# A product of 1032 columns cut into 512, 512 and 8 instead of three times 344

## The chip, the core and the metric

One core of a Trainium2 chip runs one program. The metric is the device time of one execution in microseconds. The kernel before takes 1723.78 us, the median of 3 runs (1723.3 to 1725.53). Engines are named as in the profile: PE is TensorE (matrix products), PEld its weight loads, DVE VectorE, ACT ScalarE, POOL GpSimd, SP the engine that issues most DMAs.

## The reference

One inference step of a decoder layer with model width 1024, on 1024 prompt tokens and 8 sample tokens together. The part around the change is the last one before the final norm:

```python
x = x + (jax.nn.gelu(up_a) * up_b) @ w_down
x = x + jax.nn.sigmoid(rms_norm(x, norm_ple) @ w_ple_gate) * (p[i] @ w_ple)
y = rms_norm(x, norm_final)
```

`p[i] @ w_ple` has an inner width of 256 and 1024 outputs; it is called the embedding product here. `rms_norm(x) @ w_ple_gate` has an inner width of 1024; it is called the gate product. All data are float32.

## The kernel before

Activations are kept transposed: 128 channels on the partitions, and along the free dimension all T = 1032 tokens, 1024 of the prompt and then 8 samples. A model-wide tensor is 8 such tiles (DT = 8). The program is written by hand engine by engine, with semaphores between them: `s_po` counts the products that PE has finished, `s_ev` the evictions from PSUM, `s_xo` the finished tiles of the residual XT.

[...] The loops of a product (`product`, line 1340, its matmul at 1353 in the profile) run over K tiles of 128, over the three pairs, and innermost over NCH = 3 pieces of TN = 344 columns, since 1032 = 3 x 344. [...] Two sets of three banks, 0 to 2 and 3 to 5, take turns by the number of the product (`set3`, line 323). Every matmul is preceded by its own load of a 128 x 128 weight tile, though the three pieces use the same one: PE has as many loads as matmuls.

`down_out` (line 1546) is the same with two K tiles and its own weight buffers. It serves the down projection of the ConvFFN with GH, GL, DHW and DLW, and, with PH, PL, PHW and PLW, the embedding product. The profile shows both at line 1556.

The last stage is written out at lines 1586 to 1618. PE makes the gate product of tile 0, transposes of the small state outputs, the sum of squares, and the embedding product of tile 0 (line 1608) in the midst of further transposes (`states_out`, lines 1594 and 1598), which ACT evicts from two PSUM banks in turn. Then, for each m from 1 to 7, it makes a gate product of 72 matmuls and an embedding product of 18. A product may begin when the one before the last has been evicted (`pe.wait_ge(s_ev, ...)`). After the last it transposes XT back (line 1628).

DVE follows in `ple` (line 1305): it multiplies the gate product by the inverse norm (TA, line 1308), waits for ACT's sigmoid (`s_sp`) and for the embedding product (`s_po`), multiplies the two (TB, line 1313), waits for its own eviction (`s_ev`) and adds TB to XT (line 1315). The eviction of line 1313 reads the three pieces of 344 as one view:

```python
tt(v3(TBf[:, :]), set3(n_p), v3(TA[:, :]), ALU.mult).then_inc(s_ev, 1)
```

Of the kernel before, what the change touches and what calls it, by code (L numbers as in the profile page):

```python
# [2 lines left out]

# [6 lines left out]
ALU = mybir.AluOpType  # L25
ACT = mybir.ActivationFunctionType

P = 128
D = 1024
SEQ = 1024  # L30
NB = 8
T = SEQ + NB
# [9 lines left out]
PT = PLE // P  # L42
# [43 lines left out]
N_PW0, N_G1 = N_P7 + 1, N_P7 + 2  # L86
# [49 lines left out]
def decoder_step(nc, a, out):  # L136
    ctx = ExitStack()
    with ctx:
        def sem(name):
            return ctx.enter_context(nc.semaphore(name))  # L140
# [9 lines left out]
        def at(name, shape, off, dt=F32):  # L150
            return nc.alloc_sbuf_tensor_at(name, shape, dt, offset=off)
# [24 lines left out]
        PH = at("PH", [P, PT * T], B0 + 4 * TB4, F32R)  # L176
        PL = at("PL", [P, PT * T], B0 + 6 * TB4, F32R)
# [23 lines left out]
        PHW = at("PHW", [P, 2 * D], C0 + 24576, F32R)  # L201
        PLW = at("PLW", [P, 2 * D], C0 + 16384, F32R)
# [20 lines left out]
        TA = at("TA", [P, T], T0)  # L223
        TBf = at("TB", [P, T], T0 + TB4)
# [20 lines left out]
        PS = ctx.enter_context(nc.psum_tensor("PS", [P, 8, 512], F32))  # L245
# [14 lines left out]
        s_po = sem("s_po")  # L260
        s_ev = sem("s_ev")
# [61 lines left out]
        def set3(n):  # L323

            s = n % 2
            return PS[:, 3 * s:3 * s + 3, 0:TN]
# [4 lines left out]
        def out_banks(t):  # L331

            b = (6, 0, 2, 4)[t % 4]
            return PS[0:P if t < DT else NB, b:b + 2, :]

        def v3(t):

            return t.rearrange("p (c n) -> p c n", n=TN)

        def tile(t, m):  # L340
            return t[:, bass.ts(m, T)]
# [568 lines left out]
        def _(dve):  # L910
            own = _Steps(dve, s_dv)
            link = own.link
            tt, ts_, stt = nc.vector.tensor_tensor, nc.vector.tensor_scalar, nc.vector.scalar_tensor_tensor
# [93 lines left out]
            r = A_POW  # L1007
# [42 lines left out]
            r = A_CHUNK  # L1050
# [24 lines left out]
            for two in range(2):  # L1075
                rows = slice(two * NS, two * NS + NS)
                last = nc.vector.tensor_copy(BBP[rows, :, :, two * HG:(two + 1) * HG], BB[rows, :, :, :])
# [83 lines left out]
            for q in range(CT):  # L1161
                n = N_P2 + 3 * q
# [21 lines left out]
            with dve.Fori(0, 4) as i:  # L1184
                for j in range(2):
                    n = N_P3 + 2 * j
# [15 lines left out]
            with dve.Fori(0, 4) as i:  # L1202
                own.enter(i, 2)
                for j in range(2):
                    n = N_P4 + 3 * j
                    m = i * 2 + j
# [13 lines left out]
            with dve.Fori(0, 4) as i:  # L1220
                for j in range(2):
                    n = N_P5 + j
                    m = i * 2 + j
# [81 lines left out]
            def ple(m, n_g, n_p, wg, wp):  # L1305

                dve.wait_ge(s_po, wg + 1)
                tt(v3(TA[:, :]), set3(n_g), v3(RS[:, :]), ALU.mult).then_inc(s_ev, 1)
                dve.wait_ge(s_sp, m + 1)
                dve.wait_ge(s_po, wp + 1)  # L1310
                if not isinstance(m, int) or m:
                    dve.wait_ge(s_xo, m)
                tt(v3(TBf[:, :]), set3(n_p), v3(TA[:, :]), ALU.mult).then_inc(s_ev, 1)
                dve.wait_ge(s_ev, wp + 1)
                tt(tile(XT, m), tile(XT, m), TBf[:, :], ALU.add).then_inc(s_xo, 1)

            ple(0, N_P7, N_PW0, N_P7, N_PW0)
            ple(1, N_G1, N_G1 + 1, N_G1, N_G1 + 1)
            with dve.Fori(0, 3) as i:
                for j in range(2):  # L1320
                    n = N_P7L + 2 * j
                    ple(i * 2 + (2 + j), n, n + 1, i * 4 + n, i * 4 + (n + 1))

            dve.wait_ge(s_gf, 16)
            for t in range(DT + 1):
                w = P if t < DT else NB
# [10 lines left out]
        def _(pe):  # L1337
            mm, tr = nc.tensor.matmul, nc.tensor.transpose

            def product(n, wait_n, slot_off, ks, xh, xl, ready=None, wh=WH, wl=WL):  # L1340


                if not isinstance(wait_n, int) or wait_n >= 2:
                    pe.wait_ge(s_ev, wait_n - 1)
                last = None
                for k in range(ks):
                    if ready is not None:
                        ready(k)
                    w = slice(slot_off + k * P, slot_off + (k + 1) * P)
                    for r, (ww, xx) in enumerate(((wh, xh), (wh, xl), (wl, xh))):  # L1350
                        for c in range(NCH):
                            cols = slice(k * T + c * TN, k * T + (c + 1) * TN)
                            last = mm(PS[:, 3 * (n % 2) + c, 0:TN], ww[:, w], xx[:, cols],  # L1353
                                      start=(k == 0 and r == 0), stop=(k == ks - 1 and r == 2))
                last.then_inc(s_po, 1)

            def group(g):
                pe.wait_ge(s_wl, g + 1)

            def misc(k):  # L1360
                if k >= 2:
                    pe.wait_ge(s_mf, k - 1)
                return bank(k)
# [16 lines left out]
            for t in range(DT + 1):  # L1380
                w = P if t < DT else NB
                if t in XSTEPS:
                    pe.wait_ge(s_x[XSTEPS.index(t)], 16)
                for half in range(2):
                    b = misc(M_X + 2 * t + half)
                    for m in range(4):
                        f = slice((4 * half + m) * P, (4 * half + m + 1) * P)
                        src = XN[:, t, f] if t < DT else XS[:, f]
                        last = tr(b[:, m * P:m * P + w], src, IDN[0:w, 0:w])
                    last.then_inc(s_md, 1)  # L1390
            pe.wait_ge(s_nat, 16 * (8 + 4 + 4))
            b = misc(M_VEC)
            tr(b[:, 0:NK1], VA1[:, :], IDN[0:NK1, 0:NK1])
            tr(b[:, NK1:NK1 + NK2], VA2[:, :], IDN[0:NK2, 0:NK2]).then_inc(s_md, 1)
            b = misc(M_CB)
            for t in range(CT + FT):
                last = tr(b[:, 16 * t:16 * (t + 1)], CBN[:, t * P:(t + 1) * P], IDN[0:16, 0:16])
            last.then_inc(s_md, 1)
            b = misc(M_S0)
            for c in range(2):  # L1400
                for j in range(NJ):
                    o = (c * NJ + j) * NB
                    last = tr(b[:, o:o + NB], S0N[:, c, j * P:(j + 1) * P], IDN[0:NB, 0:NB])
            last.then_inc(s_md, 1)
            for c in range(2):
                b = misc(M_CT + c)
                for e in range(4):
                    last = tr(b[:, e * P:(e + 1) * P], CN[:, c, e, :, :].rearrange("p two n -> p (two n)"), IDN[:, :])
# [28 lines left out]
            for s in range(8):  # L1437
                b = misc(M_W1 + s)
                for j in range(4):
                    c, jj = divmod(4 * s + j, NJ)  # L1440
                    last = tr(b[:, j * P:(j + 1) * P], W1T[:, c, jj, :], IDN[:, :])
# [42 lines left out]
            for q in range(CT):  # L1484
                for part in range(3):
                    g, n = G_P2 + 3 * q + part, N_P2 + 3 * q + part
# [23 lines left out]
            with pe.Fori(0, 4) as i:  # L1510
                for j in range(2):
                    n, g = N_P3 + 2 * j, G_P3 + 2 * j
# [8 lines left out]
            with pe.Fori(0, 3) as i:  # L1521
                for j in range(2):
                    n, g = N_P4 + 3 * j, G_P4 + 2 * j
                    glu(n, i * 6 + n, i * 4 + (g + 1))
                    gate(n + 3, i * 6 + (n + 3), i * 4 + (g + 2))
            n, g = N_P4 + 18, G_P4 + 12
# [14 lines left out]
            def down(n, wait_n, p):  # L1541
                pe.wait_ge(s_dl, p + 1)
                for m in range(DT):
                    down_out(n + m, wait_n + m, m, GH, GL, ready=None if m else lambda k: pe.wait_ge(s_gl, p * 2 + (2 + k)))

            def down_out(n, wait_n, m, xh, xl, wh=DHW, wl=DLW, ready=None):

                pe.wait_ge(s_ev, wait_n - 1)
                last = None
                for k in range(2):  # L1550
                    if ready is not None:
                        ready(k)
                    w = slice(k * D + m * P, k * D + (m + 1) * P)
                    for r, (ww, xx) in enumerate(((wh, xh), (wh, xl), (wl, xh))):
                        for c in range(NCH):
                            last = mm(PS[:, 3 * (n % 2) + c, 0:TN], ww[:, w], xx[:, k * T + c * TN:k * T + (c + 1) * TN],  # L1556
                                      start=(k == 0 and r == 0), stop=(k == 1 and r == 2))
                last.then_inc(s_po, 1)
# [46 lines left out]
                states_out(k)  # L1605
            rms_read(3)
            pe.wait_ge(s_dl, FP + 1)
            down_out(N_PW0, N_PW0, 0, PH, PL, PHW, PLW)
            for k in range(8, 15):
                states_out(k)  # L1610
            group(G_P7 + 1)
            product(N_G1, N_G1, D, DT, XH, XL)
            down_out(N_G1 + 1, N_G1 + 1, 1, PH, PL, PHW, PLW)
            for m in range(2, DT):
                n = N_P7L + 2 * (m - 2)
                group(G_P7 + m)
                product(n, n, (m % 2) * D, DT, XH, XL)
                down_out(n + 1, n + 1, m, PH, PL, PHW, PLW)

            pe.wait_ge(s_mf, M_OUT + 15)  # L1620
            for t in range(DT + 1):
                w = P if t < DT else NB
                if t:
                    pe.wait_ge(s_ev, max(N_P8, N_P8 + t - 3))
                for m in range(DT):
                    if t == 0:
                        pe.wait_ge(s_xo, m + 1)
                    last = tr(out_banks(t)[:, m // 4, (m % 4) * P:(m % 4 + 1) * P],
                              XT[:, m * T + t * P:m * T + t * P + w], IDN[:, :])
# [30 lines left out]
```

## Time and profile before

| | |
|---|---|
| median of 3 runs | 1723.78 us (1723.3 to 1725.53) |
| profiled execution, span from its first to its last instruction | 1725.2 us |
| PE busy, share of the span | 1614.2 us, 94% |
| DVE busy | 793.5 us, 46% |
| ACT, POOL busy | 409.0 and 397.9 us |
| mean granted TensorE clock | 0.952 |
| matmuls of the embedding product | 144, of 9980 on PE |

The profile gives of the profiled execution's time the span alone; it lies between the shortest and the longest of the runs.

The profile is of one execution. [...] Matmuls are pipelined, so the length of one record is more than its share of the time: the time of a matmul in a stream is read from start to start. "x18" merges 18 instructions in a row into one line, whose length goes from the first start to the last end. In square brackets stands the idle time of the engine before the line, and the engine and line that ended it. The chain that ended last is followed back from the last instruction, each step to what released it.

### The profile page before, as it was taken

What the parts mean: (1) busy time and instruction counts of PE and PEld (TensorE: products, weight loads), DVE (VectorE), ACT (ScalarE), POOL (GpSimd) and SP (SyncE); (2) the same over time, 40 slices, a digit from 0 to 9 for tenths busy, and PEclk for the clock granted to TensorE, in tenths of its full rate; (3) what the DMA queues carried; (4) which work ended last, traced back from release to release, by engine and by line L of the source; (5) the groups of instructions that cost most, each with busy time, mean ns of one, the idle gap of its engine ahead of it and who ended that gap; (6) DMA issues with size and microseconds to landing.
All of it is one profiled execution on the core that took longest, in us unless ns stands there. A gap on an engine that the chain in (4) does not pass through costs nothing.

```text
span 1725.2 us, 23935 instructions
## 1 busy us (share of the span) xinstructions
PE 1614.2 (94%) x9980; PEld 1576.4 (91%) x9980; DVE 793.5 (46%) x934; ACT 409.0 (24%) x443; POOL 397.9 (23%) x165
## 2 busy tenths in 40 slices
PE   5679889789999999999999999999999999989997
PEld 5578788689999999999999999999999999988997
DVE  5898674672222222222445335353453443536544
ACT  6202111113323332222312102112121121135213
POOL 3351110101222212344312213112122131135110
PEclk7789797798999999999999999999999999999999
DMA  7230411012231111233202102011021020110012
GB/s 182 104 74 26 77 49 50 24 39 75 72 99 41 45 49 49 74 98 110 73 13 73 49 24 73 30 43 61 12 73 49 24 73 12 61 50 14 26 31 111
DMA packets 149489, 99.77 MB, mean 58 GB/s; under 512 B 16928, under 2 KB 141516, under 8 KB 149374
## 3 DMA queue, kind: packets, MB, share of 16 engines
q1 hardware_dynamic: 139234, 90.53, 18.3%
q10 hardware_dynamic: 10208, 8.57, 1.7%
q8 instruction: 35, 0.57, 0.1%
q14 instruction: 12, 0.10, 0.0%
HBM read 84.82 MB, written 13.18 MB: 57 GB/s over the span
## 4 chain that ended last, share of the span: by engine, by line
PE 78%; DVE 16%; issue 2%; ACT 2%; DMA 2%; DVEq 0%; ACTq 0%; SPq 0%
PE PS L1353 62%; PE PS L1556 10%; PE PS L1477 2%; PE PS L1479 1%; DVE LAST L1237 1%; DVE S L1118 1%; DVE XL L957 1%; DMA XN<-in_x_prompt 1%; DVE XT L1257 1%; DVE ST L1116 1%; DVE TA L1235 1%; DVE TB L1155 1%; ACT TB L636 1%; DVE ST L1117 1%; DMA WST<-in_w_up 1%
## 5 line engine op out<-in xcount | busy, mean ns | idle before, releaser
L560 POOL TENSOR_TENSOR WL<-WST,WH 128x1024 fp32r<-128x1024 f32 x108 | 259.7, 2405 | 1196.5 <-ACT WH L636 1196.4
L1353 PE MATMUL PS<-XH,WH 128*128 128x344 f32 x2016 | 435.8, 325 | 27.2 <-DVE XL L957 23.0
L1353 PE MATMUL PS<-XL,WH 128*128 128x344 f32 x2016 | 432.5, 323 | 0.0
L1353 PE MATMUL PS<-XH,WL 128*128 128x344 f32 x2016 | 429.7, 322 | 0.0
L1353 PEld LDWEIGHTS PS<-XH,WH 128*128 128x128 f32 x2016 | 343.3, 191 | 31.3 <-DVE XL L957 23.0
L1353 PEld LDWEIGHTS PS<-XL,WH 128*128 128x128 f32 x2016 | 345.6, 191 | 0.0
L1353 PEld LDWEIGHTS PS<-XH,WL 128*128 128x128 f32 x2016 | 340.2, 190 | 0.0
L636 ACT ACTIVATE WH<-WST 128x1024 fp32r<-128x1024 f32 x108 | 110.3, 1021 | 289.0 <-PE PS L1353 261.3
L1257 DVE TENSOR_TENSOR XT<-PS,XT 128x1032 f32<-128x1032 f32 x88 | 107.2, 1228 | 90.6 <-PE PS L1556 90.6
L1556 PE MATMUL PS<-GH,DHW 128*128 128x344 f32 x528 | 114.6, 326 | 15.3 <-DVE XT L1257 10.9
L1556 PE MATMUL PS<-GL,DHW 128*128 128x344 f32 x528 | 112.5, 321 | 0.0
L1556 PE MATMUL PS<-GH,DLW 128*128 128x344 f32 x528 | 112.3, 321 | 0.0
L1556 PEld LDWEIGHTS PS<-GH,DHW 128*128 128x128 f32 x528 | 88.7, 190 | 19.0 <-DVE XT L1257 14.2
L636 ACT ACTIVATE GH<-TC 128x1032 fp32r<-128x1032 f32 x22 | 23.5, 1066 | 338.6 <-DVE TC L1249 338.6
L1025 DVE TENSOR_TENSOR TC<-PS,RS 128x1032 f32<-128x1032 f32 x26 | 32.0, 1232 | 138.9 <-PE PS L1353 138.7
L1556 PEld LDWEIGHTS PS<-GL,DHW 128*128 128x128 f32 x528 | 89.3, 190 | 0.0
L1556 PEld LDWEIGHTS PS<-GH,DLW 128*128 128x128 f32 x528 | 88.9, 190 | 0.0
L1235 DVE TENSOR_TENSOR TA<-PS,RS 128x1032 f32<-128x1032 f32 x22 | 27.1, 1232 | 133.7 <-PE PS L1353 133.7
L1477 PE MATMUL PS<-S,W 64*128 64x136 f32 x128 | 40.7, 471 | 30.3 <-DVE S L1145 24.9
L1477 PEld LDWEIGHTS PS<-S,W 64*128 64x128 f32 x128 | 30.5, 321 | 38.5 <-DVE S L1145 25.7
L571 POOL TENSOR_TENSOR RS<-RS,TC 128x1032 f32<-128x1032 f32 x16 | 41.6, 2600 | 63.9 <-ACT TC L636 63.9
L636 ACT ACTIVATE TB<-TA,KV 128x1032 f32<-128x1032 f32 x22 | 27.6, 1253 | 101.4 <-DVE LAST L1237 101.4
(255 smaller groups left out, 1788.1 us busy)
## 6 DMA issues: line engine op xcount, KB each, us to landing
WST<-in_w_up SPq DMA_DIRECT2D x44, 512.0 KB, 3.9
WST<-in_w_in SPq DMA_DIRECT2D x32, 512.0 KB, 4.1
DST<-in_w_down SPq DMA_DIRECT2D x11, 1024.0 KB, 5.0
xscr<-XT SPq DMA_DIRECT2D x1, 4128.0 KB, 14.7
WST<-in_w_o SPq DMA_DIRECT2D x8, 512.0 KB, 4.3
WST<-in_w_ple_gate SPq DMA_DIRECT2D x8, 512.0 KB, 3.7
out_y_prompt<-OUTT SPq DMA_DIRECT2D x8, 512.0 KB, 2.7
XN<-in_x_prompt ACTq DMA_DIRECT2D x3, 1024.0 KB, 13.0
```

The lines of the kernel that those rows point to most:

```text
L560: nc.gpsimd.tensor_tensor(WL[:, w], WST[:, slot, 0:tiles * P], WH[:, w].bitcast(F32), ALU.subtract).then_inc(s_wl, 1)
L571: nc.gpsimd.tensor_tensor(RS[:, :], RS[:, :], sq[:, :], ALU.add).then_inc(s_acc, 1)
L636: copy = lambda o, i, f=ACT.Copy, **k: nc.scalar.activation(o, i, f, **k)
L957: stt(tile(XL, m), xt, gain, tile(XH, m).bitcast(F32), ALU.mult, ALU.subtract).then_inc(s_xl, 1)
L1025: tt(v3(o), set3(n), v3(RS[:, :]), ALU.mult).then_inc(s_ev, 1)
L1116: tt(t1, src, w[0], ALU.mult)
L1117: link(tt(t2, src, w[1], ALU.mult))
L1235: tt(v3(TA[:, :]), set3(n), v3(RS[:, :]), ALU.mult).then_inc(s_ev, 1)
L1257: tt(xm, set3(n + m), xm, ALU.add).then_inc(s_ev, 1)
L1353: last = mm(PS[:, 3 * (n % 2) + c, 0:TN], ww[:, w], xx[:, cols], start=(k == 0 and r == 0), stop=(k == ks - 1 and r == 2))
L1477: mm(o, W2[rows, c, 4 * q + gl // 2, HG:HG + P], S[rows, c, gl // 2, 0:UC], start=(c == 0), stop=False)
L1556: last = mm(PS[:, 3 * (n % 2) + c, 0:TN], ww[:, w], xx[:, k * T + c * TN:k * T + (c + 1) * TN], start=(k == 0 and r == 0), stop=(k == 1 an ...
```

## The change

The embedding product gets a function of its own, `ple_out`, which is called in place of `down_out`. It takes the 1032 columns as 512, 512 and 8. The order of the work, the waits, the weight loads (one a matmul) and the number of matmuls stay. The eviction on DVE (line 1313) becomes two instructions, one over the two pieces of 512 and one over the 8; the second signals `s_ev`. Fifteen blank lines at the file's head are removed.

```diff
-                tt(v3(TBf[:, :]), set3(n_p), v3(TA[:, :]), ALU.mult).then_inc(s_ev, 1)
+                b = 3 * (n_p % 2)
+                halves = lambda t: t[:, 0:SEQ].rearrange("p (c n) -> p c n", n=512)
+                tt(halves(TBf), PS[:, b:b + 2, 0:512], halves(TA), ALU.mult)
+                tt(TBf[:, SEQ:T], PS[:, b + 2, 0:NB], TA[:, SEQ:T], ALU.mult).then_inc(s_ev, 1)
                 dve.wait_ge(s_ev, wp + 1)
                 tt(tile(XT, m), tile(XT, m), TBf[:, :], ALU.add).then_inc(s_xo, 1)
...
+            def ple_out(n, wait_n, m):
+
+                pe.wait_ge(s_ev, wait_n - 1)
+                last = None
+                for k in range(PT):
+                    w = slice(k * D + m * P, k * D + (m + 1) * P)
+                    for r, (ww, xx) in enumerate(((PHW, PH), (PHW, PL), (PLW, PH))):
+                        for c, (t0, t1) in enumerate(((0, 512), (512, SEQ), (SEQ, T))):
+                            last = mm(PS[:, 3 * (n % 2) + c, 0:t1 - t0], ww[:, w], xx[:, k * T + t0:k * T + t1],
+                                      start=(k == 0 and r == 0), stop=(k == 1 and r == 2))
+                last.then_inc(s_po, 1)
...
-            down_out(N_PW0, N_PW0, 0, PH, PL, PHW, PLW)
+            ple_out(N_PW0, N_PW0, 0)
...
-            down_out(N_G1 + 1, N_G1 + 1, 1, PH, PL, PHW, PLW)
+            ple_out(N_G1 + 1, N_G1 + 1, 1)
...
-                down_out(n + 1, n + 1, m, PH, PL, PHW, PLW)
+                ple_out(n + 1, n + 1, m)
```

## Rows read from the trace of the kernel before

**Rows 1.** The page, parts 1 and 4: engines' busy time, and the chain's shares.

```profile
PE 1614.2 (94%) x9980; PEld 1576.4 (91%) x9980; DVE 793.5 (46%) x934; ACT 409.0 (24%) x443; POOL 397.9 (23%) x165
...
PE 78%; DVE 16%; issue 2%; ACT 2%; DMA 2%; DVEq 0%; ACTq 0%; SPq 0%
```

**Rows 2.** Stretches: length, busy PE, PEld, DVE, ACT, POOL, clock, DMA share, GB/s.

```profile
1605.00:1704.00 99.00, 99.00 (x630) 99.00 (x629) 36.18 (x21) 15.74 (x15) 12.01 (x5) 1.00 0.08 21
1595.00:1605.00 10.00, 8.30 (x62) 6.00 (x60) 7.83 (x2) 6.43 (x12) 0.00 (x0) 1.00 0.20 52
```

**Rows 3.** The chain of waits, in order of time: start us, us, what.

```profile
1597.95 2.83 PE PS L1556 x18
...
1605.07 11.36 PE PS L1353 x72
1616.43 2.83 PE PS L1556 x18
...
1701.63 2.85 PE PS L1556 x18
1704.50 1.24 DVE TB L1313
```

**Rows 4.** The timeline of PE, 341 to 343 us: start us, us, instructions merged.

```profile
341.47 1.06 PE L1353 MATMUL PS<-XL,WH 128*128 128x344 f32 x3
342.33 1.02 PE L1353 MATMUL PS<-XH,WL 128*128 128x344 f32 x3
```

**Rows 5.** Two stretches, columns as in rows 2.

```profile
331.00:332.00 1.00, 1.00 (x5) 0.93 (x4) 0.00 (x0) 0.00 (x0) 0.00 (x0) 0.50 0.02 6
341.10:343.00 1.90, 1.90 (x8) 1.90 (x8) 0.04 (x1) 1.27 (x2) 0.00 (x0) 0.50 0.44 113
```

**Rows 6.** The timeline of the weight loads, embedding product of tile 1.

```profile
1616.11 0.50 PEld L1556 LDWEIGHTS PS<-PH,PHW 128*128 128x128 f32 x3
1616.58 0.50 PEld L1556 LDWEIGHTS PS<-PL,PHW 128*128 128x128 f32 x3
```

**Rows 7.** The timeline of the matmuls, same product.

```profile
1616.74 0.64 PE L1556 MATMUL PS<-PL,PHW 128*128 128x344 f32 x3
```

**Rows 8.** The timeline of the weight loads where a down product starts from idle.

```profile
1495.11 0.46 PEld L1556 LDWEIGHTS PS<-GH,DHW 128*128 128x128 f32 x3 [1.27 <-DVE XT L1257]
1495.53 0.51 PEld L1556 LDWEIGHTS PS<-GL,DHW 128*128 128x128 f32 x3
```

**Rows 9.** Instructions of single lines: duration ns min/median/max, first and last start, forms.

```profile
L1452 PEld LDWEIGHTS PS<-W,BBP x64: 106/110/110, 162.3 to 169.1; 128*32 128x32 f32 x64
...
L1556 PEld LDWEIGHTS PS<-PH,PHW x48: 187/188/192, 1597.7 to 1703.0; 128*128 128x128 f32 x48
...
L1373 PE MATMUL PS<-RS,ONES x18: 450/452/455, 76.1 to 1594.6; 128*128 128x344 f32 x18
...
L1421 PEld LDWEIGHTS PS<-IDN,AP x42: 135/196/219, 77.9 to 125.5; 16*128 16x128 f32 x42
...
L1477 PEld LDWEIGHTS PS<-S,W x128: 282/333/335, 197.9 to 399.1; 64*128 64x128 f32 x128
```

**Rows 10.** The timeline of PE, the first sum of squares (float32, not float32r).

```profile
76.12 1.90 PE L1373 MATMUL PS<-RS,ONES 128*128 128x344 f32 x6
```

**Rows 11.** The timeline of the weight loads, transposes of 16 columns.

```profile
77.95 1.31 PEld L1421 LDWEIGHTS PS<-IDN,AP 16*128 16x128 f32 x20 [0.48 <-issue]
```

**Rows 12.** The timeline of the weight loads, a state product (float32).

```profile
331.14 0.79 PEld L1477 LDWEIGHTS PS<-S,W 64*128 64x128 f32 x3
```

**Rows 13.** DVE instructions of single lines, columns as in rows 9.

```profile
L1313 DVE TENSOR_TENSOR TB<-PS,TA x8: 1231/1233/1234, 1608.1 to 1704.5; 128x1032 f32<-128x1032 f32 x8
...
L1285 DVE TENSOR_TENSOR PL<-PS,PH x1: 174/174/174, 1535.8 to 1535.8; 128x16 fp32r<-128x16 f32 x1
...
L1156 DVE SCALAR_TENSOR_TENSOR TB<-CB,KV,TB x22: 225/228/2120, 825.7 to 1540.5; 128x8 f32<-128x8 f32 x22
```

## The prediction

> **What bounds the kernel now.** I read the page first: PE is busy for 94% of the span, and the chain that ended last is 78% PE [rows 1]. Such a share is a mean over stages, so next come the stretches. In the last stage, where gate products and embedding products alternate, PE is busy for 99.00 us of 99.00 at a granted clock of 1.00, the 2.4 GHz level, with DVE at 36 us and ACT and POOL below 16 [rows 2]. The chain of waits says the same in order of time: from 1605.07 to 1704.48 it stays on PE, 72 matmuls of L1353 (a gate product) and 18 of L1556 (an embedding product) in turn, and nothing else stands in it [rows 3]. Whatever a matmul of this product gains or loses there moves the end by as much. The first embedding product, at 1597.95, stands in the chain too [rows 3]; the transposes after it feed ACT, which feeds PE, so this alternation only moves along.
>
> From the chain comes the price of a matmul: from the start at 1605.07 to the start at 1701.63 are 96.56 us, in which 7 x 72 + 6 x 18 = 612 matmuls ran, so 157.8 ns each. Three of them, one pass over the 1032 columns with one weight tile, are a trio of 473.4 ns.
>
> **What the 157.8 ns are made of.** At the half clock (0.50, 1.2 GHz) three such matmuls of 344 columns start 0.86 us before the next three [rows 4, 5], 286.7 ns each, which is 344/1.2: one column a cycle and nothing more. At 2.4 GHz the columns alone take 143.3 ns, so 14.5 ns are paid beside them. Each matmul has its own weight load. In steady state a load starts when the matmul before it starts: the second three loads begin at 1616.58, their matmuls at 1616.74, one slot later [rows 6, 7]. What a load itself takes shows where PE starts from idle: at 1495.11 the first three loads start 0.42 us before the next three, elsewhere 0.47 [rows 6, 8]. With two slots of 0.158 in it, the first load took 0.10 to 0.11 us. The records' lengths agree: 110 ns for 32 columns of weights, 188 for 128 [rows 9], 0.81 ns a column, 104 for 128. I take 106. Today it lies under 143 ns of columns.
>
> **The change, part by part.**
>
> Count: 8 tiles x 2 halves of K x 3 products = 48 trios. Each keeps three loads and three matmuls, so no instruction is added on PE, and the waits and counts are the same.
>
> The two matmuls of 512 columns: 213.3 ns of columns at 2.4 GHz. If the 14.5 ns are per matmul, 227.8 each. The lower end is an extra of 2.9 ns, from the float32 matmuls of 344 columns (two cycles a column: (1.90 - 0.45)/5 = 289.6 ns against 286.7) [rows 9, 10]: 216.2. The upper end is an extra in proportion to the columns: 157.8 x 512/344 = 234.9. I take 227.8, which is the operation's own extra and lies between the two.
>
> The matmul of 8 columns: 3.3 ns of columns. Its own load runs under the 512 columns before it. But the load of the next matmul starts only when the 8 columns do, and they hide 3 ns of it, so PE waits out that load: 106 ns from start to start. Ends: a slot of 61.8 ns, the nearest short matmul behind a load of 128 columns, a transpose of 16 columns ((1.31 - 0.135)/19) [rows 9, 11], and a slot of 157.8 as today. An extra for the hand-over can be at most 14 ns: at the half clock the loads of L1477, 128 columns or 213 ns, fit a slot of (0.79 - 0.333)/2 = 228 ns [rows 5, 9, 12]. So 106 to 120, and I take 106, from the rows nearest in operation and type.
>
> [...]
>
> Trio: 2 x 227.8 + 106 = 561.6, against 473.4: 88.2 ns more. Not every trio pays. The last of tile 0 is followed by transposes whose weights have 9 columns, and after the last of tile 7 the path goes to DVE; these two cost 2 x 227.8 + 17.8 = 473.4, no change. So 46 x 88.2 = 4.06 us.
>
> DVE: the product of the embedding with the gate (L1313) is one instruction of 1233 ns over 1032 columns [rows 13] and becomes one over 1024 and one over 8. Nearest rows for the small one: 174 ns for 16 columns out of PSUM, 228 for 8 in SBUF [rows 13]. In tiles 0 to 6 it is free, since DVE is busy for 36 us of the 99 [rows 2]. If that cover were gone it would cost 8 x 0.17. In tile 7 the eviction stands in the chain, at 1704.50 [rows 3], ahead of L1315 and the last transposes: 0.17 us, between 0 and 0.23. Queued behind it on DVE is only L1315, whose waiter is PE's last transpose.
>
> What is late next: ACT's WH waits for the embedding product and so comes 0.5 us later a tile, but its next use is a gate product more than 11 us away, and DMAs of that stage move 21 GB/s [rows 2]. Clearing blank lines shifts line numbers only.
>
> Sum: 4.06 + 0.17 = **4.2 us more**. The profiled execution's span is 1725.2 us, 0.08% above the median of 1723.78 and inside the runs' 1723.3 to 1725.53; I expect a span of 1729.4 and a median of 1728.0 (+0.24%). The measurement of this kernel can tell 0.2%, 3.4 us, from no change. With 216.2 and 106 the sum is 3.1 us, with 234.9 and 120.6 it is 5.6: the likeliest case's own range is 1726.9 to 1729.4.
>
> **The rivals.**
>
> The load is hidden anyway (not slower). If PE can hold the weights of two matmuls ahead, the 8 columns cost 3.3 + 14.5 = 17.8 ns and the trio 473.4, no change but DVE's 0.17: 1723.9. Below 17.8 ns for the 8 columns the change gains; with an extra of 2.9 everywhere it is 438.6 a trio, 1.7 us less, or 1722.3 with DVE. [...] Against it: in rows 6 and 7 no load starts more than one slot ahead. And 1032 columns take 430.0 ns at 2.4 GHz, so no split can gain more than 48 x 43.4 ns = 2.1 us, 0.12%. 6%.
>
> The short slot is 61.8 ns, as with the transposes: 517.4 a trio, 2.0 + 0.17 us, 1726.0. For it: their loads too have 128 columns [rows 9]. Against it: those records are 135 ns long, this type's 188 [rows 9]. 8%.
>
> The slot of today is set by the load and its hand-over, not by the columns, and 8 columns take the whole 157.8 ns. With 227.8 for the long ones 613.4 a trio, 6.4 + 0.17 us, 1730.4; with 216.2, 5.5 us. For it: the slots are not those of the columns. Against it: the 0.10 to 0.11 us at 1495 [rows 8] and the fit at the half clock. 8%.
>
> The clock falls in the embedding products, because the array idles for some 100 ns in each trio. At 1.2 GHz a trio is 2 x 426.7 + 213 = 1066 ns, 27 us more, 1751. For it: the stage at 331 us ran at 0.50 with PE in records all the time [rows 5]. Against it: the stretch from 1595 to 1605 kept 1.00 with PE busy for 8.30 of 10 us [rows 2]. 2%.
>
> That the change does nothing is excluded by the count: the same 48 trios are issued with other widths.
>
> **How the numbers follow.** The forecast has 74%, of which 68 lie above 0.2% and 6 below it (the 3.1 us end). Slower: 68 + 8 (whole slot) + 2 (clock) = 78%. Within 0.2%: 6 + 8 (61.8 ns) + 6 (hidden) = 20%. Faster has 2% for what no row shows, as the column count rules out this mechanism. The range goes from the short slot, 1725.9, to just above the whole slot, 1730.6; it leaves out the hidden load, the clock and the faster case, some 10%, and some ends of the others.
>
> **What would show it.** In the changed trace: matmuls of 512 columns 216 to 235 ns from start to start; the start after a matmul of 8 columns 106 to 120 ns behind it; an embedding product of 18 matmuls 3.4 us in the chain instead of 2.83; gate products still 11.36; clock 1.00; a second DVE instruction of about 0.17 us before L1315. The forecast is wrong if the 18 matmuls take 2.9 us or less, if the clock row falls, or if DVE or ACT enters the chain between 1605 and 1704 us.

## The result and the profile after

| | before | after |
|---|---|---|
| median of 17 runs each, taken side by side | 1726.84 us (1723.13 to 1729.36) | 1730.82 us (1724.84 to 1732.79) |
| ratio | | 1.0023, 95% interval 1.0015 to 1.0032 |
| profiled execution: own time | not given | 1732.61 us |
| profiled execution: span | 1725.2 us | 1730.8 us |

The change makes the kernel slower by 4.0 us (2.6 to 5.5 us by the interval). The forecast was 4.2 us. The forecast time, 1728.0 us in a range of 1725.9 to 1730.6, is missed all the same, by 0.2 us at the upper end, because the kernel before takes 1726.84 us in these runs and not the 1723.78 on which the forecast stood. The two matters are told apart below.

The page's first part, after; against [rows 1] PE is busy for 5.0 us more and its loads for 1.3.

```profile
PE 1619.2 (94%) x9980; PEld 1577.7 (91%) x9980; DVE 793.8 (46%) x942; ACT 408.9 (24%) x443; POOL 397.3 (23%) x165
```

The same two stretches as in [rows 2], after. The clock is still 1.00 in both, so the rival in which it falls is out. The loads are no longer busy all the time: 95.29 us of 99, because the record of a load, 188 ns long, covers a slot of 344 columns (158 ns) but not one of 512 (233 ns).

```profile
1605.00:1704.00 99.00, 98.80 (x606) 95.29 (x606) 35.03 (x28) 15.70 (x16) 11.98 (x5) 1.00 0.08 21
1595.00:1605.00 10.00, 8.50 (x56) 5.76 (x55) 7.82 (x2) 6.13 (x10) 0.00 (x0) 1.00 0.18 52
```

The chain of waits, after (start us, us, what; the gate product is now line 1341, the embedding product 1542, the two evictions 1300 and 1301). It answers to [rows 3].

```profile
1598.71 3.34 PE PS L1542 x18
...
1606.35 11.36 PE PS L1341 x72
1617.71 3.34 PE PS L1542 x18
1621.05 11.46 PE PS L1341 x72
...
1706.55 3.36 PE PS L1542 x18
1709.91 0.02 issue
1709.93 1.23 DVE TB L1300
1711.16 0.08 DVE TB L1301
```

The stretch is still PE's alone. An embedding product takes 3.34 us instead of 2.83, and the gate product behind it 11.46 instead of 11.36: it pays for the load that the last 8 columns leave uncovered. The first gate product, at 1606.35, has no such matmul ahead of it and keeps its 11.36. From the start at 1617.71 to the one at 1706.55 there are six periods, each an embedding product and a gate product, of 14.81 us; in [rows 3], from 1616.43 to 1701.63, six of 14.20.

So the trace accounts for the change: 6 x 0.607 = 3.64 us in the periods, 0.51 in the product of tile 0, 0.51 in the last one, and on DVE 1.23 + 0.08 instead of 1.24, 0.07 more: 4.73 us. Behind the two evictions another 0.1 us is the clock's and not the change's: the first transposes of XT (line 1628) take 0.49 us in the chain instead of 0.34, because the granted clock is already 0.50 there (1712.60 to 1713.20), where before it was still 1.00 (1707.10 to 1707.60).

The timeline of the weight loads and then of the matmuls, tile 1, after (groups of three instructions). They answer to [rows 6] and [rows 7]. The kernel splits the weights and the activations each in a high and a low part and adds up three pairs of them, high x high, high x low and low x high, in matmuls of type float32r: PHW and PLW are the parts of the weights here, PH and PL those of the activations, and WH and WL, written by ACT and POOL, the weights of the gate product.

```profile
1618.01 0.54 PEld L1542 LDWEIGHTS PS<-PL,PHW 128*128 128x128 f32 x3
1618.59 0.53 PEld L1542 LDWEIGHTS PS<-PH,PLW 128*128 128x128 f32 x3
1619.16 0.54 PEld L1542 LDWEIGHTS PS<-PH,PHW 128*128 128x128 f32 x3
```

```profile
1618.03 0.72 PE L1542 MATMUL PS<-PL,PHW 128*128 128x512 f32 x3
1618.61 0.71 PE L1542 MATMUL PS<-PH,PLW 128*128 128x512 f32 x3
1619.18 0.72 PE L1542 MATMUL PS<-PH,PHW 128*128 128x512 f32 x3
1619.76 0.48 PE L1542 MATMUL PS<-PL,PHW 128*128 128x512 f32 x1
```

A trio takes (1619.76 - 1618.03)/3 = 0.577 us in these lines and (14.807 - 11.36)/6 = 0.574 on average over the six periods, where it took 0.473. The trio has to be divided by the loads, not by the matmul records, since a record can begin before its weights' load has ended: the first of the three here begins at 1618.03 and is 0.48 us long, and the record of its load runs from 1618.01 for 0.19 us. The trace's starts of single loads, in nanoseconds, are 108, 239 and 231 apart in the trio from 1618.01 (the line's 0.54 us is 0.108 + 0.239 and one record of 0.19): the load for the first 512 columns begins with the 8 columns before it, within 2 ns, and the next load begins 108 ns later, which is the slot of the 8 columns; 239 and 231 are the two of 512.

The single lines on DVE, after (duration ns min/median/max), against [rows 13]:

```profile
L1301 DVE TENSOR_TENSOR TB<-PS,TA x8: 155/156/156, 1610.5 to 1711.1; 128x8 f32<-128x8 f32 x8
...
L1300 DVE TENSOR_TENSOR TB<-PS,TA x8: 1225/1225/1227, 1609.4 to 1709.9; 128x1024 f32<-128x1024 f32 x8
```

### The profile page after: what moved, and what is told of

Its sections match the earlier page's. It is cut to its first block, busy times and chain, and to the rows that moved or that the text cites. A ratio compares the mean times of both kernels' runs of the same rounds, so it can differ in the third digit from the quotient of the medians.

```text
span 1730.8 us, 23943 instructions
## 1 busy us (share of the span) xinstructions
PE 1619.2 (94%) x9980; PEld 1577.7 (91%) x9980; DVE 793.8 (46%) x942; ACT 408.9 (24%) x443; POOL 397.3 (23%) x165
## 4 chain that ended last, share of the span: by engine, by line
PE 78%; DVE 16%; issue 2%; ACT 2%; DMA 2%; DVEq 0%; ACTq 0%; SPq 0%
PE PS L1341 62%; PE PS L1556 9%; PE PS L1465 2%; PE PS L1542 2%; PE PS L1467 1%; DVE LAST L1222 1%; DVE S L1103 1%; DVE XL L942 1%; DVE XT L1242 1%; DMA XN<-in_x_prompt 1%; DVE ST L1101 1%; DVE TA L1220 1%; DVE TB L1140 1%; ACT TB L621 1%; DVE ST L1102 1%
```

## The experiments

Each kernel is the changed one with the edit shown; the last is the kernel before, unchanged. Beside the ratio to the kernel before, which is uncertain by about 0.1%, each has a sharper measure in its trace: the time from the start of tile 0's embedding product to the end of the span. Everything ahead of that start is the same code in all of them. The measure still holds some 0.1 us of the clock's, by where it falls in the transposes at the end.

| kernel | start of tile 0's embedding product, us | span, us | from there to the end, us | against before |
|---|---|---|---|---|
| before [rows 3] | 1597.95 | 1725.2 | 127.25 | |
| before, again | 1594.19 | 1721.4 | 127.21 | -0.04 |
| the change | 1598.71 | 1730.8 | 132.09 | +4.84 |
| 512, 392, 128 | 1593.17 | 1722.6 | 129.43 | +2.18 |
| 512, 264, 256 | 1597.01 | 1724.2 | 127.19 | -0.06 |
| without the 8 columns | 1594.26 | 1721.1 | 126.84 | -0.41 |
| 8 columns in a row | 1596.12 | 1728.3 | 132.18 | +4.93 |
| in a row, half loads | 1594.44 | 1724.6 | 130.16 | +2.91 |

### Pieces of 512, 392 and 128

```diff
-                        for c, (t0, t1) in enumerate(((0, 512), (512, SEQ), (SEQ, T))):
+                        for c, (t0, t1) in enumerate(((0, 512), (512, 904), (904, T))):
```

DVE evicts the three pieces in three instructions.

> The pieces are 512, 392 and 128 columns instead of 512, 512 and 8 (eviction on DVE in three instructions). Theory A, the exposed load: a matmul's slot is the larger of 108 ns (the load of the next weights) and about 3.8 + 0.448 ns a column (from 157.8 for 344 and 233 for 512). Then the trio is 233 + 179 + 108 = 520 ns against 473 before and 574 after: 46 x 47 ns = 2.2 us, and 0.2 us of DVE, 2.4 us more than before (ratio 1.0014), and an embedding product of 18 matmuls takes 3.1 us. Theory B, narrow float32r pieces run at several cycles a column: at four, 128 columns take 217 ns, the trio 629 and the kernel is 7 us slower (1.0042). Theory C, a short piece costs a fixed penalty whatever its width and beside its own columns (108 ns at 8 columns, so some 160 at 128): trio 572, 4.7 us (1.0027).

Measured: ratio 1.0010 (1.0001 to 1.0019), in the trace 2.18 us more. The chain of waits of this kernel:

```profile
1640.85 3.06 PE PS L1543 x18
1643.91 11.41 PE PS L1342 x72
1655.33 3.06 PE PS L1543 x18
```

The period is 14.48 us, 0.28 above 14.20: 47 ns a trio, what theory A gives. By the starts of single loads the slots of 392 and 128 columns are 179 and 108 ns. Theories B (7 us) and C (4.7 us) are out: 128 columns are not slow in themselves, and their own time, some 58 ns by estimate (at the 0.45 ns a column that one of 512 takes), lies inside the load.

### Pieces of 512, 264 and 256

The same edit with 264 and 256.

> The pieces are 512, 264 and 256 columns (eviction on DVE in three instructions). Theory A, the exposed load: 256 columns (118 ns) just cover the load of 108, so the trio is 233 + 122 + 118 = 473 ns, as before the change: no difference but 0.2 us of DVE (ratio 1.0001), a product of 18 matmuls takes 2.84 us. Theory B, pieces narrower than 344 columns run at float32's two cycles a column: 223 + 216 instead of 122 + 118, trio 672, 9 us slower (1.0053). Theory C, unequal pieces or a full bank of 512 cost by themselves: the trio stays near 574 and the kernel 4.7 us slower (1.0027).

Measured: ratio 1.0003 (0.9994 to 1.0013), in the trace 0.06 us less. The chain of waits:

```profile
1672.22 2.82 PE PS L1543 x18
1675.04 11.37 PE PS L1342 x72
1686.41 2.82 PE PS L1543 x18
```

The period is 14.19 us, before's. 256 columns, 117 ns by the starts of single loads, cover a load of 108, and neither unequal pieces nor one of 512 columns, the whole width of a bank as the kernel declares `PS` (128 x 8 x 512), cost anything that these 0.06 us could show.

### Without the matmuls of 8 columns

```diff
-                        for c, (t0, t1) in enumerate(((0, 512), (512, SEQ), (SEQ, T))):
+                        for c, (t0, t1) in enumerate(((0, 512), (512, SEQ))):
...
-                tt(TBf[:, SEQ:T], PS[:, b + 2, 0:NB], TA[:, SEQ:T], ALU.mult).then_inc(s_ev, 1)
+                tt(TBf[:, SEQ:T], TA[:, SEQ:T], TA[:, SEQ:T], ALU.mult).then_inc(s_ev, 1)
```

> The matmuls of 8 columns are left out of the embedding product (the eighth sample columns of that product are not computed; DVE squares the gate there instead), 12 matmuls a tile remain. Theory A: each short matmul costs 108 ns, the long ones 233 each: a tile's 12 take 2.80 us, the kernel is 46 x 108 = 5.0 us faster than the changed kernel and 0.3 us faster than before (ratio 0.9998). Rival: the short ones cost little by themselves and slow the long ones down (their loads come late): without them the long ones fall to 216 to 228 ns, a tile's 12 take 2.59 to 2.74 us, 0.8 to 2.0 us faster than before (0.9988 to 0.9995).

Measured: ratio 0.9999 (0.9990 to 1.0008), in the trace 0.41 us less than before and 5.25 less than the change. The chain of waits:

```profile
1626.84 2.78 PE PS L1542 x12
1629.62 11.37 PE PS L1341 x72
1640.99 2.79 PE PS L1542 x12
1643.78 11.37 PE PS L1341 x72
```

Twelve matmuls of 512 columns take 2.78 us, 232 ns each, hardly less than beside the short ones, where the average is (574 - 108)/2 = 233. So the short matmuls do not slow the long ones: the 0.65 us by which the period falls are their own slots, 6 x 108 ns. Within three pieces of 344 the same 8 columns cost 473 less 2 x 232, some 9 ns a trio.

### The 8 columns of a tile in a row

```diff
-                for k in range(PT):
...
+                for cs in (((0, 0, 512), (1, 512, SEQ)), ((2, SEQ, T),)):
+                    for k in range(PT):
...
+                            for c, t0, t1 in cs:
```

> All twelve matmuls of 512 columns of a tile first, then the six of 8 columns in a row, then the next gate product. Theory A: each short matmul still exposes one load of 128 columns, 108 ns from start to start in the row; the tile takes the same as in the changed kernel (14.8 us with its gate product) and the kernel is about 4.6 us slower than before (ratio 1.0027). Rival: the price lies in the turn from a short matmul to a long one, so six in a row run at the 62 ns of the transposes or less: 46 ns x 5 x 8 = 1.8 us less than the changed kernel, 2.8 us more than before (1.0016).

Measured: ratio 1.0035 (1.0024 to 1.0047), in the trace 4.93 us more than before, 0.09 more than the change. The timeline of PE in the last tile:

```profile
1706.68 0.17 PE L1543 MATMUL PS<-PH,PHW 128*128 128x8 f32 x1
1706.70 0.25 PE L1543 MATMUL PS<-PL,PHW 128*128 128x8 f32 x1
1706.82 0.25 PE L1543 MATMUL PS<-PH,PLW 128*128 128x8 f32 x1
1706.93 0.25 PE L1543 MATMUL PS<-PH,PHW 128*128 128x8 f32 x1
1707.04 0.25 PE L1543 MATMUL PS<-PL,PHW 128*128 128x8 f32 x1
1707.15 0.25 PE L1543 MATMUL PS<-PH,PLW 128*128 128x8 f32 x1
```

In the row a short matmul follows the last every 0.11 us. The price is not in the turn from short to long: wherever they stand, each costs one load.

### The same row with loads half as wide

```diff
-                        w = slice(k * D + m * P, k * D + (m + 1) * P)
+                        w0 = k * D + m * P
...
+                                h = P if c < 2 else P // 2
-                                last = mm(PS[:, 3 * (n % 2) + c, 0:t1 - t0], ww[:, w], xx[:, k * T + t0:k * T + t1],
+                                last = mm(PS[0:h, 3 * (n % 2) + c, 0:t1 - t0], ww[:, w0:w0 + h], xx[:, k * T + t0:k * T + t1],
```

The minus lines are those of the kernel with the row. On DVE the 8 columns take two instructions instead of one, a half of the partitions each.

> As the six matmuls of 8 columns in a row, but these six with only the first 64 of their 128 weight columns (the upper half of the outputs is not computed for the eighth sample columns; DVE squares the gate there). Theory A: the slot of a short matmul is the load of the next weights, two cycles a weight column, so 53 ns and some 4 of hand-over for 64 columns instead of the 111 measured for 128: five intervals of 57 to 62 ns a tile, 0.25 us a tile and 2.0 us in all less than with full loads; the gate product's load after the sixth stays 108. Rival: 111 ns is a fixed price of a short matmul, whatever it loads: no difference to the full loads.

Measured: ratio 1.0016 (1.0006 to 1.0026), in the trace 2.91 us more than before, 2.02 less than with full loads. The timeline of PE, same place:

```profile
1703.12 0.20 PE L1545 MATMUL PS<-PL,PHW 128*64 128x8 f32 x1
1703.17 0.20 PE L1545 MATMUL PS<-PH,PLW 128*64 128x8 f32 x1
1703.23 0.20 PE L1545 MATMUL PS<-PH,PHW 128*64 128x8 f32 x1
1703.29 0.20 PE L1545 MATMUL PS<-PL,PHW 128*64 128x8 f32 x1
1703.35 0.20 PE L1545 MATMUL PS<-PH,PLW 128*64 128x8 f32 x1
```

On PE nothing has changed but the width of these weights (and of the outputs that they give), and the slot falls from 0.11 to 0.058 us: the slot follows the width of the load. That the 2.02 us come out as forecast is partly luck. PE alone gains 2.18, from 111.30 to 109.12 us between the start of tile 0's embedding product and the end of tile 7's (1707.42 and 1703.56); DVE's extra instruction costs some 0.26 in the chain, and the first transposes after it take 0.34 us instead of 0.49.

Whether it is the load of the matmul's own weights or of the next ones shows at the sixth short matmul, which has 64 columns itself and is followed by the 128 of the gate product. The chain of waits:

```profile
1642.28 3.08 PE PS L1545 x18
1645.36 11.46 PE PS L1342 x72
1656.83 3.08 PE PS L1545 x18
```

The gate product still takes 11.46 us, against 11.36 behind tile 0's transposes: it pays for a full load (111 ns by the starts of single loads), though the matmul ahead of it had a half one. So the slot of a short matmul is the load of the weights that come next.

### The kernel before, again

No edit.

> The kernel before, unchanged, to see the scatter of its runs beside the granted clock of each. Theory: the runs differ by how often TensorE's clock is at its lower level in the first 430 us, where PE waits often; runs with a higher mean clock are shorter, about 2 us a 0.001 of mean clock, and the ratio to the kernel before is 1.000. From the 430th us to the embedding product of tile 0 all profiled executions take the same within 0.2 us. Rival: the scatter lies in DMA or spreads over the span, and the clock does not order the runs.

Measured: ratio 1.0003 (0.9994 to 1.0012). From tile 0's embedding product on, the two executions agree within 0.04 us. Ahead of it, from the last start at line 1477 (399.4 and 395.8 us), they take 1198.6 and 1198.4, within the 0.2 expected; over all eight traces this stretch varies by 0.5. So nearly the whole difference of 3.8 us in span is there by the 400th us. The same line in the first and in this execution, the matmuls of TH (min/median/max ns, first and last start):

```profile
L1353 PE MATMUL PS<-TH,WH x192: 318/320/327, 708.6 to 798.4; 128*128 128x344 f32 x192
```

```profile
L1353 PE MATMUL PS<-TH,WH x192: 318/320/327, 705.0 to 794.8; 128*128 128x344 f32 x192
```

At the first of them 3.6 us of the 3.8 are already there. That the clock orders the runs holds in one set and not in this one. The 17 runs of the changed kernel follow it at some 2 us a 0.001, from 1732.55 to 1732.68 us at 0.950 down to 1724.84 at 0.954. But at the one mean clock of 0.953 runs of this kernel and of before beside it lie between 1723.19 and 1727.20 us. In the two traces the granted clock of the first 430 us is 0.82 and 0.83. What makes the early part longer or shorter stays open: whether the clock is its cause or follows the same waits was not tried.

## Why the prediction was right, and where it was not

The direction and the size of the change hold: 4.0 us (2.6 to 5.5) by the runs, 4.7 to 4.8 by the traces, against 4.2 forecast and 3.1 to 5.6 for the likeliest case. That 4.2 lies so near the 4.0 of the medians is partly luck; the traces, which are sharper, show 0.5 more.

The count of trios and the path hold. All 48 stand in the chain, PE alone sets the stage, ACT's and DVE's work stays hidden, and one of the two trios without an exposed load can be seen: in tile 0, from the start of the embedding product to that of the gate product are 7.64 us (1598.71 to 1606.35) instead of 7.12, five trios' worth and not six. One of its signs is missed: "gate products still 11.36" holds for tile 0 alone, and the others take 11.46, since the load that a tile's last 8 columns leave uncovered is the gate product's first. The sum had that load among its 46, the sign had not.

The slot of 8 columns, "106 ns from start to start", holds: 108 in the changed kernel, 111 in a row. The price that was taken from loads starting out of idle [rows 8] was the right one, and the four experiments with widths, order and loads agree with it. Of the rivals, the hidden load (no change), the slot of 61.8 ns and the whole slot of 157.8 are all out by the same numbers. The 61.8 ns of the transposes [rows 11] were no floor for this: with half loads the slot is 58.

The term that was mis-sized is the matmul of 512 columns. "If the 14.5 ns are per matmul, 227.8 each" was taken; the trace shows (574 - 108)/2 = 233, near the upper end, 234.9, which is the extra in proportion to the columns. The other widths say the same: 232 for 512 without short ones, and 512, 264 and 256 together the same 473 as three of 344. Most of the extra grows with the columns; some 4 ns of it, by estimate from the slots of 512, 392, 344, 264 and 256 columns (232, 179, 158, 122 and 117 ns), do not. So the trio rose by 101 ns and not by 88, 46 x 101 = 4.65 us and not 4.06, and with DVE the change costs some 0.5 us more than the sum said. The argument for 227.8, that it lay between two ends, was none: two widths were needed to tell a fixed extra from one in proportion, and the trace of before has one of this product. The columns' own 143.3 and 213.3 ns, over which the extra is counted, are an estimate too: no trace gives the clock in GHz. [rows 4] show 286.7 ns for 344 columns at a granted clock of 0.50; the prediction's 1.2 GHz reads that as one column a cycle, and its 2.4 GHz is the double, for 1.00.

DVE's small instruction takes 156 ns by its record, but its step in the chain is 0.08 us and the eviction as a whole 0.07 longer than before, less than the 0.17 assumed, since the two overlap in part: in tile 7 the small one's record begins at 1711.07, and the large one's ends at 1711.16.

The step that failed for the time itself is the base: "The profiled execution's span is 1725.2 us, 0.08% above the median of 1723.78 and inside the runs' 1723.3 to 1725.53". It sets a span against times. The changed kernel's runs list both: 1732.61 and 1730.8, 1.8 us apart, the same 1.8 in its other runs, and 1723.19 and 1721.4 in the profiled execution of the kernel before, again. With 1.8 on top, an estimate, the execution that I read took some 1727.0 us, which lies outside the three runs and not among them. The three were short ones, among the four shortest of the 17, whose median is 1726.84. So the base was 3.1 us too low: 1726.84 + 4.2 = 1731.0, against 1730.82 measured. What is shown is that the base was off; a reading of 1727.0 would have told so, but that it lies so near the median is luck, since one execution is one draw from runs of 1723.13 to 1729.36 us.

The range failed with it, as it had no term for the base. The early part, the same code in all traces, varies by up to 5.5 us from one execution to another (1593.17 to 1598.71 in the table), more than the whole change, and other sets of runs of the unchanged kernel have medians of 1725.19 (29 runs) and 1725.57 us (21 runs). Why it varies stays open. The span was missed too, 1730.8 against 1729.4: of the 1.4 us, 0.76 are there ahead of the change (1598.71 against 1597.95), and the rest is the 512 columns and the clock at the end, less what DVE was forecast to cost.

## What to carry to other kernels

In these runs, at a granted clock of 1.00, a float32r matmul took the time of its own columns (0.45 to 0.46 ns each, from 117 ns for 256 to 232 for 512) or of the next matmul's weight load (108 to 111 ns for 128 columns of weights), whichever was longer. Cutting the free dimension into pieces was free where every piece covered a load (256 columns did, with 117 ns) and cost the rest of a load for each piece that did not (8 columns, and 128 with some 58 ns of their own by estimate): equal pieces were the safe cut, and the remainder belonged in them, where the 8 columns cost some 9 ns and not 108. Where the change is smaller than the scatter of whole runs, compare the traces from the first instruction that differs to the end. A forecast of a whole time needs a base from more than three runs and, in its range, a term for their scatter; and a span is not a time.

## What the runs showed of the hardware

The float32r matmul at the granted clock of 1.00 took nearly the same time a column at both widths: 157.8/344 = 0.459 ns and 232/512 = 0.453 ns. At 0.50 it took 286.7/344 = 0.833 ns [rows 4], so a column takes a tenth more at 1.00 than half of that, 0.417. Why was not tried and stays open. The float32 matmul of 344 columns took 289.6 ns at 1.00 [rows 10], 1.8 times the 157.8 of float32r. The slot of a matmul of 8 columns follows the width of the weights loaded next: 111 ns for 128 columns, 58 for 64.
